# The first six tiles behind three norms, multiplied from rows not yet normalised; a new order of the query part

## The chip, the cores and the metric

The program runs on the eight cores of one Trainium2 chip (trn2). Each core owns 128 of the 1024 token positions and computes 32 positions ahead of them again (the halo), which the convolution and the attention of layer 0 need. Nothing is exchanged between the cores. The metric is the device time of the slowest core in microseconds (us), and the kernel is compared by the median of several runs.

## What is computed

A two-layer decoder trunk with D = 1024, in fp32 accuracy. The part that matters here is the chain of norms and linear layers:

```python
def layer_norm(x, g, b, eps=1e-5):
    mu = jnp.mean(xf, axis=-1, keepdims=True)
    var = jnp.mean(jnp.square(xf - mu), axis=-1, keepdims=True)
    y = (xf - mu) * lax.rsqrt(var + eps)
    return y * g + b

for layer in range(DEPTH):                     # DEPTH = 2, ALPHA = 4 ** 0.25
    y = hybrid_mixer(x, ...) if layer == 0 else conv_module(x, ...)
    x = layer_norm(ALPHA * x + y, norm_mix_g[layer], norm_mix_b[layer])
    f = (jax.nn.silu(x @ w_gate) * (x @ w_up)) @ w_down      # FFN hidden 2816
    x = layer_norm(ALPHA * x + f, norm_ffn_g[layer], norm_ffn_b[layer])
```

`hybrid_mixer` projects x to u, v (a gated MLP), queries, keys and gates, runs a sparse attention, and ends in the product with w_out. `conv_module` is a product with w_in (gate and value), a causal convolution of 31 taps, a layer norm, and a product with w_out. An affine norm in front of a product can be taken apart: with z the row before the norm, W^T(g(z - mu)r + b) = r (W^T(g z) - mu W^T g) + W^T b.

## The kernel before

Activations lie transposed: features on the 128 partitions in eight tiles of 128 (KT = 8), tokens along the free dimension, t = 160 (with the halo) up to norm 1 and the conv input, 128 from the convolution on. A product in fp32 accuracy is made of three passes over bf16-like halves: with hi the fp32r rounding and lo the rest, the stationary hi part of the weights multiplies [hi | lo] of the activations, 2t columns side by side (L650), and the lo part of the weights multiplies the bf16 activations, t columns (L657). ACT later copies the second t columns of a PSUM bank to `half` (L1018, L1252), DVE adds them to the first (L1348, L1658): a *total*. The FFN's banks go round in six, so item n + 6 waits for the total of item n.

Weights stream in chunks of 512 KB, one per output tile (the down layers cut theirs otherwise). SP loads a chunk to a raw buffer (4, later 5 more: L468), ACT casts it to hi (L408) once a slot is free, DVE subtracts to get lo (L419, a *split*), which frees the raw buffer. How far ACT and DVE run ahead in that stream is set by `upto(n)` calls at fixed places of each engine's program: inside the output loops by `linear_ahead`, ahead of and behind a norm by `after(BEHIND[e], ...)`.

There are five norms over the features: e = 0 behind w_out, 1 behind down0, 2 inside the conv module, 3 behind conv_out, 4 behind down1. DVE adds the residual of each output tile (L1574 to L1579), ACT squares it (L1174), PE sums the rows and squares by a product with a constant matrix (L809, L793, L819: the norm's *shares*). Then ACT copies the mean (L1179), DVE subtracts it tile by tile (L1510) and makes the reciprocal of the deviation (L1541), multiplies (L1515), ACT applies g and b twice, to `act_r` hi (L1193) and to `res` (L1198), and DVE makes act_r lo (L1521). During norms 0, 1, 2 and 3 PE runs 32 filler products each on `ident_b` (L524, `stay_busy`) between its waits. Behind the norm the first six items run side by side, all six at k = 0, then all at k = 1 (`linear(*six)`), so that PE can follow the norm tile by tile. Behind norms 1 and 3 ACT loads another function table (L1200, Sigmoid or Silu) before its next casts.

In the query part PE makes the last tiles of gv, then q (4 tiles), gates and u (4 tiles); DVE totals q_f, makes the scaled halves of the queries, `qs_m` for own tokens and `qs_h` for the halo, hi by ACT (L1086) and rest by DVE (L1370), then totals u; the first logits (L722) wait for all eight halves.

## Time and profile before

| | |
|---|---|
| median of 3 runs (lowest, highest) | 553.33 us (551.33, 556.74) |
| the profiled execution | 553.08 us |
| its span on core 1, the slowest | 551.1 us (all cores 546.2 to 551.1) |
| busy in the span: PE, DVE, ACT | 93%, 79%, 68% |
| mean granted TensorE clock of the cores | 0.983 to 0.992 |
| weights and inputs read | 108.26 MB, 198 GB/s over the span |

The span runs from the first to the last instruction of the slowest core; the remaining 2.0 us lie around it. The profile's lines name an operation by engine, the kernel's line, and output <- inputs. The stages of the span: projections and query part to 122 us, attention to 192, w_out to 210, norm 0, the first FFN (gate and up from 228, down from 306), norm 1 at 336, the convolution from 353, conv_out to 427, norm 3, the second FFN from 441, its down layer to 541, and norm 4.

### The profile page before, as it was taken

The numbers are of one execution on the slowest core, as the hardware profiler recorded it, in microseconds if no ns is written. First come the engines' busy times: TensorE is split into PE (matmuls) and PEld (weight loads), VectorE is DVE, ScalarE is ACT, GpSimd is POOL, SyncE is SP. The second block draws the span as 40 slices with busy tenths as digits, with TensorE's granted clock in tenths as the row PEclk, the third lists the DMA queues.
The fourth block names the chain that finished last, engine by engine and source line by source line (L and its number), as shares of the span: only waits on it lengthen the run. The fifth ranks groups of instructions, "written<-read, shape, count | busy, mean of one in ns | idle before, by whom it ended". The sixth has DMA issues, their size and how long they took to land.

```text
span 551.1 us, 12066 instructions; the slowest of 8 cores (546.2 to 551.1 us)
## 1 busy us (share of the span) xinstructions
PE 513.8 (93%) x4692; PEld 451.9 (82%) x4692; DVE 433.1 (79%) x811; ACT 376.4 (68%) x715; POOL 31.5 (6%) x85
## 2 busy tenths in 40 slices
PE   7999999969999997999999998999889889997994
PEld 6557898756676786999999997999879789996893
DVE  4753423558999788999997997899847899998795
ACT  4553324467888667899888675975648879988753
POOL 2110000151100001000000001100000100000000
PEclk9999999999999999999999999999999989999898
DMA  8980457589422069699998696477602099999951
GB/s 230 334 221 0 150 119 120 152 154 170 136 78 70 9 181 318 191 318 334 340 297 266 187 318 237 156 256 206 186 3 78 5 296 336 339 323 325 310 173 38
DMA packets 39844, 109.64 MB, mean 199 GB/s; under 512 B 3667, under 2 KB 14803, under 8 KB 39619
## 3 DMA queue, kind: packets, MB, share of 16 engines
q1 hardware_dynamic: 39040, 106.41, 63.4%
q0 software_dynamic: 640, 2.09, 1.8%
q8 instruction: 37, 0.61, 0.4%
q10 hardware_dynamic: 108, 0.38, 0.2%
q14 instruction: 19, 0.16, 0.1%
HBM read 108.26 MB, written 0.60 MB: 198 GB/s over the span
## 4 chain that ended last, share of the span: by engine, by line
PE 55%; DVE 23%; DMA 9%; issue 7%; ACT 6%; POOL 0%; ACTq 0%; SPq 0%; DVEq 0%
PE ps L650 19%; PE ps L657 9%; DVE w_lo L419 6%; PE ps L556 4%; DMA late_raw<-in_weights 4%; PE ps L584 4%; DVE late_lo L419 3%; PE ps L763 3%; PE ps L749 3%; DMA w_raw<-in_weights 3%; DVE tap_w L1478 2%; PE ps L566 2%; PE ps L590 2%; DMA onehot<-in_bucket_onehot 2%; ACT w_hi L408 1%
## 5 line engine op out<-in xcount | busy, mean ns | idle before, releaser
L419 DVE TENSOR_TENSOR w_lo<-w_raw,w_hi 128x1024 bf16<-128x1024 f32 x62 | 75.5, 1232 | 20.4 <-ACT w_hi L408 20.2
L408 ACT CAST w_hi<-w_raw 128x1024 fp32r<-128x1024 f32 (+1 forms) x64 | 65.2, 1033 | 8.9 <-DMA w_raw<-in_weights 8.5
L650 PE MATMUL ps<-act_r,w_hi 128*128 128x320 f32 (+1 forms) x336 | 60.2, 317 | 2.0 <-DVE q_f L1350 2.0
L419 DVE TENSOR_TENSOR w_lo<-late_raw,w_hi 128x1024 bf16<-128x1024 f32 x47 | 56.8, 1220 | 5.5 <-ACT w_hi L408 5.3
L650 PEld LDWEIGHTS ps<-act_r,w_hi 128*128 128x128 f32 (+1 forms) x336 | 49.7, 186 | 3.0 <-DVE q_f L1350 2.4
L408 ACT CAST w_hi<-late_raw 128x1024 fp32r<-128x1024 f32 x47 | 48.5, 1043 | 3.2 <-DMA late_raw<-in_weights 3.2
L419 DVE TENSOR_TENSOR late_lo<-late_raw,late_hi 128x1024 bf16<-128x1024 f32 x41 | 49.5, 1220 | 0.1
L408 ACT CAST late_hi<-late_raw 128x1024 fp32r<-128x1024 f32 x41 | 42.3, 1043 | 1.4 <-DMA late_raw<-in_weights 1.4
L650 PE MATMUL ps<-act_r,late_hi 128*128 128x320 f32 x216 | 40.3, 320 | 1.6 <-DVE act_r L1531 0.9
L419 DVE TENSOR_TENSOR late_lo<-w_raw,late_hi 128x1024 bf16<-128x1024 f32 x31 | 37.5, 1220 | 0.6 <-ACT late_hi L408 0.4
L650 PE MATMUL ps<-h_r,w_hi 128*128 128x320 f32 (+1 forms) x192 | 31.2, 302 | 4.6 <-ACT w_hi L408 3.6
L650 PEld LDWEIGHTS ps<-act_r,late_hi 128*128 128x128 f32 x216 | 32.3, 188 | 3.0 <-issue 1.6
L650 PE MATMUL ps<-act_r_m,w_hi 128*128 128x256 f32 x216 | 32.3, 291 | 1.5 <-DVE act_r_m L1521 1.1
L556 PE MATMUL ps<-x_r,w_hi 128*128 128x512 f32 (+1 forms) x128 | 30.8, 390 | 2.3 <-DVE x_r L415 1.7
L650 PE MATMUL ps<-act_r_m,late_hi 128*128 128x256 f32 x200 | 31.7, 299 | 1.1 <-DVE sum_f L1658 0.8
L556 PEld LDWEIGHTS ps<-x_r,w_hi 128*128 128x128 f32 x128 | 23.1, 188 | 10.8 <-DVE x_r L415 4.5
L408 ACT CAST late_hi<-w_raw 128x1024 fp32r<-128x1024 f32 x31 | 31.9, 1042 | 0.0
L650 PEld LDWEIGHTS ps<-h_r,w_hi 128*128 128x128 f32 x192 | 27.0, 188 | 5.6 <-ACT w_hi L408 4.3
L865 PE MATMUL ps<-rep,tap_w 128*64 128x128 f32 x512 | 29.7, 273 | 1.8 <-DVE conv_y L1607 1.8
L865 PEld LDWEIGHTS ps<-rep,tap_w 128*64 128x64 f32 x512 | 27.8, 136 | 2.9 <-issue 2.0
L657 PE MATMUL ps<-act_b,w_lo 128*128 128x160 bf16 (+1 forms) x336 | 29.5, 234 | 0.0
L650 PEld LDWEIGHTS ps<-act_r_m,w_hi 128*128 128x128 f32 x216 | 27.6, 190 | 2.0 <-issue 1.5
(248 smaller groups left out, 1109.7 us busy)
## 6 DMA issues: line engine op xcount, KB each, us to landing
w_raw<-in_weights SPq DMA_DIRECT2D x94, 512.0 KB, 6.7
late_raw<-in_weights SPq DMA_DIRECT2D x88, 512.0 KB, 6.7
nbias<-bias_scratch SPq DMA_DIRECT2D x6, 512.0 KB, 12.0
...
```

The costliest lines, as they stand in the source:

```text
L408: nc.scalar.copy(out, raw).then_inc(hi_done, 1)
L419: e.tensor_tensor(lo_part(c, 0, c.cols), raw, hi_part(c, 0, c.cols), ALU.subtract).then_inc(c.lo[0], 1)
L556: nc.tensor.matmul(ps[:, banks[h], 0:n], hi_part(c, k * P, (k + 1) * P), x_r[:, x, k, t0 + h * n:t0 + (h + 1) * n], start=(k == 0 and x == ...
L566: last = nc.tensor.matmul(ps[:, banks[h], 0:n], lo_part(c, k * P, (k + 1) * P), x_b[:, k, t0 + h * n:t0 + (h + 1) * n], start=False, stop= ...
L584: nc.tensor.matmul(out, x_r[:, x, k, t * P:(t + 1) * P], hi_part(c, *cut), start=(k == 0 and x == 0), stop=False)
L590: last = nc.tensor.matmul(out, x_b[:, k, t * P:(t + 1) * P], lo_part(c, *cut), start=False, stop=(k == KT - 1))
L650: nc.tensor.matmul(ps[0:m, b, 0:2 * t], hi_part(c, o_, o_ + m), x(k)[0], start=(k == 0), stop=False)
L657: last = nc.tensor.matmul(ps[0:m, b, 0:t], lo_part(c, o_, o_ + m), x(k)[1], start=False, stop=(k == tiles - 1))
L749: last = nc.tensor.transpose(ps[0:w, b, j * P:(j + 1) * P], probs[:, u % 2, c0:c0 + w], ident[:])
L763: last = nc.tensor.matmul(ps[at % 2 * DH:(at % 2 + 1) * DH, b, 0:P], v, probs_t[0:w, gi % 3, j * P:(j + 1) * P], start=(at < 2), stop=(at ...
L865: last = nc.tensor.matmul(taps_sum(c)[g * BAND:(g + 1) * BAND], tap_w[:, c % TAP_SLOTS, g, j, :], rep[:, c, g, at:at + TM], start=(j == 0) ...
L1478: nc.vector.tensor_tensor(tap_w[:, c % TAP_SLOTS, g], tap_cols[:, c, g].unsqueeze(2).broadcast_to(shape), band[:].unsqueeze(1).broadcast_t ...
```

## The change

Three things change together.

**Early tiles at norms 0, 1 and 3** (`EARLY_NORMS`). While the output tiles come in, ACT makes from each not yet normalised row z the products g z: the hi part in fp32r and a bf16 copy (`early_parts`, two activations per tile), and DVE the rest of hi (`early_rest`). Two columns, g and b themselves, are appended, so that the product gives W^T g and W^T b as well: 2(t + 2) = 324 or 260 columns. PE runs five items for k = 0 to 3, then the norm's shares, then k = 4 to 7, then the sixth item alone, then the 48 lo products of all six (`early_products`). The fillers of these norms are gone. DVE corrects the totals with mean and deviation in `fixed`. The copies and totals of the first two pairs stand inside the norm's loop, after k = 4 and k = 7 (`EARLY_AT`). The activation behind them takes W^T b as its bias.

```diff
+        def fixed(e, f):
+            t, x = NORM_T[e], sum_f[:, (2 * f) % 4:(2 * f) % 4 + 2, :]
...
+                ins = nc.vector.scalar_tensor_tensor(out=x[:, n, 0:t], in0=mean[:, 0:t], scalar=x[:, n, t:t + 1], in1=x[:, n, 0:t],
+                                                     op0=ALU.mult, op1=ALU.subtract)
...
+            nc.vector.scalar_tensor_tensor(out=x[:, :, 0:t], in0=x[:, :, 0:t], scalar=-1.0,
+                                           in1=rstd[:, 0:t].unsqueeze(1).broadcast_to([P, 2, t]),
+                                           op0=ALU.mult, op1=ALU.mult).then_inc(pre_fixed, 1)
...
         def norm(e):
             t = NORM_T[e]
+            if e in EARLY_NORMS:
+                early_rest(e, KT - 1)
+                upto(after(BEHIND[e], AT_ONCE - 1), dve)
             dve.wait_ge(ln_mean, 2 * e + 1)
```
```diff
+            for k in range(KT):
+                if k == 4:
+                    norm_squares(e)
+                pe.wait_ge(pre_lo, early_count(e, k + 1))
...
+                for item in items[:-1]:
+                    product(item, k)
```
```diff
+        def early_parts(e, k):
+            t, g = NORM_T[e], col("norm_g", NORM_PARAM[e] * KT + k)
+            nc.scalar.mul(pre_hl(t, k)[:, 0, 0:t], norm_tile(e, k), g).then_inc(pre_hi, 1)
+            nc.scalar.mul(pre_b[t][:, k, 0:t], norm_tile(e, k), g).then_inc(pre_bf, 1)
```

On PE, from the last w_out item (an item is 8 hi and 8 lo products) through norm 0, before:

```order
L650 MATMUL ps<-cat_r,w_hi 128x320 x8
L657 MATMUL ps<-cat_b,w_lo 128x160 x8
L809 MATMUL ps<-res,mean_w 128x160 x2
L819 MATMUL ps<-sq_sum,mean_w 128x160
L793 MATMUL ps<-square,mean_w 128x160 x2
L809 MATMUL ps<-res,mean_w 128x160
L793 MATMUL ps<-square,mean_w 128x160
L524 MATMUL ps<-ident_b 128x128 x32
L650 MATMUL ps<-act_r,late_hi_89 128x320
L650 MATMUL ps<-act_r,late_hi_91 128x320
```

and in the changed kernel, where pre_tap and pre_rest hold g z:

```order
L707 MATMUL ps<-cat_r,w_hi 128x320 x8
L714 MATMUL ps<-cat_b,w_lo 128x160 x8
L867 MATMUL ps<-res,mean_w 128x160 x2
L925 MATMUL ps<-pre_tap_137,late_hi_89 128x324
L925 MATMUL ps<-pre_tap_137,w_hi 128x324 x4
L925 MATMUL ps<-pre_tap_137,late_hi_89 128x324
L925 MATMUL ps<-pre_tap_137,w_hi 128x324 x4
L925 MATMUL ps<-pre_tap_137,late_hi_89 128x324
L925 MATMUL ps<-pre_tap_137,w_hi 128x324 x4
L925 MATMUL ps<-pre_tap_137,late_hi_89 128x324
L925 MATMUL ps<-pre_tap_137,w_hi 128x324 x4
L877 MATMUL ps<-sq_sum,mean_w 128x160
L851 MATMUL ps<-square,mean_w 128x160 x2
```

The squares' shares (sq_sum and square) stand behind the products of five items for four values of k (two rows per k); the fillers are gone.

**Splits move.** The lo splits of the first six items now stand ahead of the norm on DVE, and all hi casts ahead of the mean on ACT. On DVE, from the end of conv_out into norm 3, before:

```order
L1574 TENSOR_TENSOR res<-res,ps 128x128
L1576 SCALAR_TENSOR_TENSOR res<-ps,cols,res 128x128
L1510 TENSOR_TENSOR res<-res,mean 128x128
L1537 TENSOR_TENSOR rstd<-ps,rstd 128x128
L1510 TENSOR_TENSOR res<-res,mean 128x128 x2
L1541 RECIPROCAL rstd<-rstd 128x128
```

and behind the norm's loop:

```order
L1521 TENSOR_TENSOR act_r_m<-res,act_r_m 128x128 x3
L419 TENSOR_TENSOR w_lo<-late_raw,w_hi 128x1024 x3
L419 TENSOR_TENSOR w_lo<-w_raw,w_hi 128x1024
L419 TENSOR_TENSOR late_lo_94<-w_raw,late_hi_93 128x1024
L1658 TENSOR_TENSOR sum_f<-ps,half 128x2x128
L419 TENSOR_TENSOR late_lo_96<-w_raw,late_hi_95 128x1024
L1667 TENSOR_TENSOR h_f<-sum_f,silu_f 128x128
```

In the changed kernel the same two places:

```order
L1784 TENSOR_TENSOR res<-res,ps 128x128
L1786 SCALAR_TENSOR_TENSOR res<-ps,cols,res 128x128
L1668 SCALAR_TENSOR_TENSOR pre_rest_91<-res,cols,pre_rest_91 128x128 x2
L433 TENSOR_TENSOR w_lo<-late_raw,w_hi 128x1024 x3
L433 TENSOR_TENSOR w_lo<-w_raw,w_hi 128x1024
L1718 TENSOR_TENSOR res<-res,mean 128x128
L1745 TENSOR_TENSOR rstd<-ps,rstd 128x128
L1718 TENSOR_TENSOR res<-res,mean 128x128 x2
L1749 RECIPROCAL rstd<-rstd 128x128
```

and behind the loop:

```order
L1729 TENSOR_TENSOR act_r_m<-res,act_r_m 128x128 x2
L433 TENSOR_TENSOR w_lo<-w_raw,w_hi 128x1024
L1698 SCALAR_TENSOR_TENSOR sum_f<-mean,sum_f 128x128 x2
L1704 SCALAR_TENSOR_TENSOR sum_f<-sum_f,rstd 128x2x128
L433 TENSOR_TENSOR late_lo_96<-w_raw,late_hi_95 128x1024
L1877 SCALAR_TENSOR_TENSOR h_f<-sum_f,silu_f 128x128
L433 TENSOR_TENSOR late_lo_98<-w_raw,late_hi_97 128x1024
L1698 SCALAR_TENSOR_TENSOR sum_f<-mean,sum_f 128x128 x2
L1704 SCALAR_TENSOR_TENSOR sum_f<-sum_f,rstd 128x2x128
L433 TENSOR_TENSOR late_lo_100<-late_raw,late_hi_99 128x1024
```

Four splits moved from behind the norm to ahead of it; two operations with mean and one with rstd per pair came in behind it. At norm 0 two splits move so. In down0 three splits that stood behind norm 1 now come between the sums of output tiles 6 and 7. One late slot (hi and lo of a chunk) and the last slot of the tap weights make room for the new tiles (`LATE_SLOTS` 5 to 4).

**The query part.** The last gv tile is multiplied chunk by chunk and frees its four slots one at a time (`gv_used`), ACT casts the chunks of q 2 and 3 between the two gelus of v, and `query_parts` puts all of qs_m ahead of qs_h. The logits of a unit wait only for the query halves that they read.

```diff
-        for r in range(2):
-            rows = slice(r * DH, (r + 1) * DH)
-            for cut, dst in ((slice(0, TM), qs_m), (slice(TM, TX), qs_h)):
+        for cut, dst in ((slice(0, TM), qs_m), (slice(TM, TX), qs_h)):
+            for r in range(2):
+                rows = slice(r * DH, (r + 1) * DH)
...
+            if u < G + 1:
+                pe.wait_ge(q_lo, 8 if halo else 2 * (g % 2) + 2)
```

On DVE, before (w_lo is a split, ISA the first adds of bias and mask):

```order
L419 TENSOR_TENSOR w_lo<-w_raw,w_hi 128x1024
L1350 SCALAR_TENSOR_TENSOR q_f<-ps,half 128x160 x2
L419 TENSOR_TENSOR w_lo<-w_raw,w_hi 128x1024
L1350 SCALAR_TENSOR_TENSOR q_f<-ps,half 128x160
L1348 TENSOR_TENSOR g_sum<-ps,half 24x160
L1370 TENSOR_TENSOR qs_m<-q_f,qs_m 64x4x128 x2
L1370 TENSOR_TENSOR qs_h<-q_f,qs_h 64x4x32 x2
L1370 TENSOR_TENSOR qs_m<-q_f,qs_m 64x4x128 x2
L1370 TENSOR_TENSOR qs_h<-q_f,qs_h 64x4x32 x2
L1348 TENSOR_TENSOR u_f<-ps,half 128x160 x4
L1389 ISA probs,low<-ps,nbias 128x1024
```

and in the changed kernel:

```order
L433 TENSOR_TENSOR w_lo<-w_raw,w_hi 128x1024
L1491 SCALAR_TENSOR_TENSOR q_f<-ps,half 128x160 x3
L1489 TENSOR_TENSOR g_sum<-ps,half 24x160
L1517 TENSOR_TENSOR qs_m<-q_f,qs_m 64x4x128 x2
L433 TENSOR_TENSOR w_lo<-w_raw,w_hi 128x1024
L1489 TENSOR_TENSOR u_f<-ps,half 128x160 x2
L1517 TENSOR_TENSOR qs_m<-q_f,qs_m 64x4x128 x2
L1489 TENSOR_TENSOR u_f<-ps,half 128x160 x2
L1541 ISA probs,low<-ps,nbias 128x1024
```

The qs_h rests are gone from this piece; in the changed kernel they stand behind the six ISA rows of the first unit. The split of u's last chunk stands behind the first two qs_m rests, and the first two u totals ahead of the other two.

## Rows read from the trace of the kernel before

**Rows 1.** Windows: length, busy PE, PEld, DVE, ACT, POOL (instructions), PEclk, DMA share, GB/s
```profile
120.00:123.00 3.00, 0.91 (x5) 0.76 (x6) 2.43 (x8) 1.41 (x7) 2.84 (x9) 1.00 0.94 151
123.00:126.50 3.50, 3.49 (x11) 2.42 (x10) 2.68 (x9) 3.29 (x9) 2.02 (x9) 0.52 0.84 149
228.00:293.00 65.00, 65.00 (x584) 61.31 (x582) 62.85 (x89) 56.51 (x97) 0.00 (x0) 1.00 0.98 317
353.00:397.00 44.00, 42.16 (x559) 39.18 (x560) 42.58 (x68) 29.76 (x67) 0.00 (x0) 1.00 0.72 225
411.00:427.00 16.00, 15.56 (x156) 14.86 (x156) 12.39 (x39) 13.85 (x28) 2.05 (x7) 1.00 0.22 68
427.00:441.00 14.00, 11.80 (x121) 10.53 (x120) 11.81 (x33) 11.16 (x25) 2.57 (x8) 1.00 0.03 5
441.00:488.00 47.00, 45.64 (x482) 43.96 (x483) 47.00 (x69) 40.80 (x74) 0.00 (x0) 0.96 1.00 327
488.00:512.00 24.00, 19.38 (x188) 18.05 (x186) 21.42 (x33) 20.38 (x36) 0.00 (x0) 1.00 0.99 318
```

**Rows 2.** Waits of PE from 100 to 128 us; then DVE's timeline there
```profile
PE ps L697 <- DVE u_f L1348: 2.1, 1, 2.1
PE ps L650 <- DVE q_f L1350: 2.0, 2, 1.2
...
118.77 0.60 DVE L1370 TENSOR_TENSOR qs_h<-q_f,qs_h 64x128 fp32r<-64x128 f32 x2
...
123.84 1.23 DVE L1389 CUSTOM_DVE_ANT_1 probs<-ps,nbias 128x1024 f32<-128x1024 f32 x1 [0.71 <-PE ps L722]
```

**Rows 3.** Timeline of DVE at norm 0: start, length, line, operation, idle before
```profile
211.27 0.32 DVE L1579 TENSOR_TENSOR res<-res,ps 128x160 f32<-128x160 f32 x1
...
212.84 0.33 DVE L1510 TENSOR_TENSOR res<-res,mean 128x160 f32<-128x160 f32 x1 [1.24 <-ACT mean L1179]
...
222.62 1.21 DVE L419 TENSOR_TENSOR w_lo<-late_raw,w_hi 128x1024 bf16<-128x1024 f32 x1
...
226.24 0.49 DVE L1658 TENSOR_TENSOR sum_f<-ps,half 128x320 f32<-128x320 f32 x1
...
235.93 0.48 DVE L1658 TENSOR_TENSOR sum_f<-ps,half 128x320 f32<-128x320 f32 x1
```

**Rows 4.** Timeline of PE behind norm 0
```profile
236.56 1.42 PE L650 MATMUL ps<-act_r,late_hi 128*128 128x320 f32 x8
...
238.34 1.42 PE L650 MATMUL ps<-act_r,late_hi 128*128 128x320 f32 x8
...
239.60 0.73 PE L657 MATMUL ps<-act_b,late_lo 128*128 128x160 bf16 x8
```

**Rows 5.** Timeline of DVE around norm 1
```profile
336.04 0.32 DVE L1574 TENSOR_TENSOR res<-res,ps 128x160 f32<-128x160 f32 x1 [1.75 <-PE ps L657]
...
347.83 3.48 DVE L419 TENSOR_TENSOR w_lo<-w_raw,w_hi 128x1024 bf16<-128x1024 f32 x3
...
363.33 2.35 DVE L1478 TENSOR_TENSOR tap_w<-tap_cols,band 128x1024 f32<-128x1024 f32 x2
```

**Rows 6.** Timeline of DVE around norm 3
```profile
428.47 0.29 DVE L1510 TENSOR_TENSOR res<-res,mean 128x128 f32<-128x128 f32 x1 [0.88 <-ACT mean L1179]
...
437.44 3.48 DVE L419 TENSOR_TENSOR w_lo<-late_raw,w_hi 128x1024 bf16<-128x1024 f32 x3
...
452.06 0.42 DVE L1658 TENSOR_TENSOR sum_f<-ps,half 128x256 f32<-128x256 f32 x1
```

**Rows 7.** Timeline of ACT at norm 3
```profile
430.75 0.49 ACT L1193 ACTIVATE act_r_m<-res,cols 128x128 fp32r<-128x128 f32 x1 [1.34 <-DVE res L1515]
...
436.54 0.48 ACT L1198 ACTIVATE res<-res,cols 128x128 f32<-128x128 f32 x1
...
437.04 1.28 ACT L1200 ACT_TABLE_LOAD   x1
...
438.33 0.20 ACT L1200 ACTIVATE table<-eps 128x1 f32<-128x1 f32 x1
```

More of the change, by code:

```diff
@@ L80 @@
 LATE_RAWS = 5
-LATE_SLOTS = 5
+LATE_SLOTS = 4
+PRE_TAP = 6
 AHEAD = 1
@@ L575, in tensor_program, with token_major_by_chunk @@
         keys(3)
+        def token_major_by_chunk(cs, t, out, n, per):
+            for j, c in enumerate(cs):
+                for part in range(3):
+                    for k in range(j * per, (j + 1) * per):
+                        cut = ((k % per) * n, (k % per + 1) * n)
+                        x, w = (x_r[:, part, k, t * P:(t + 1) * P], hi_part(c, *cut)) if part < 2 else (
+                            x_b[:, k, t * P:(t + 1) * P], lo_part(c, *cut))
+                        last = nc.tensor.matmul(out, x, w, start=(k == 0 and part == 0), stop=(k == KT - 1 and part == 2))
+                last.then_inc(gv_used, 1)
+            return last
         def token_major(cs, t, out, n, per):
@@ L1420, in vector_program @@
         adds(0, 0, 1, 2)
+        for n in range(4, 8):
+            query_rest(n)
         dve.wait_ge(gt_out, 1 + G)
@@ new lines, in early_total, with sums, total_pair @@
+        def early_total(e, c):
+            if e == 1:
+                sums(c)
+            else:
+                total_pair(e // 3, c)
+        def sums(c):
+            for n, name in enumerate(("conv_gate", "conv_value")):
+                total((name, c), sum_f[:, (2 * c + n) % 4, 0:width((name, c))])
+        def total_pair(layer, f):
+            item = (f"gate{layer}", f)
+            w, s, b = width(item), COPY[item], lin_bank[item]
+            dve.wait_ge(lo_out, s + 2)
+            nc.vector.tensor_tensor(sum_f[:, (2 * f) % 4:(2 * f) % 4 + 2, 0:w], ps[:, b:b + 2, 0:w],
+                                    half[:, half_at(s):half_at(s) + 2, 0:w], ALU.add).then_inc(sum_done, 2)
```

275 lines of the change are left out of this document (206 added, 69 removed).

## The prediction

> **What bounds the kernel now.** The page's first part names TensorE (PE) the busiest engine, before VectorE (DVE) and ScalarE (ACT). That is a mean over stages with different limits, so the table of windows is the view to read [rows 1]. Behind norm 0 (228 to 293 us) PE is busy 65.00 of 65 us and DVE 62.85: PE sets the pace, DVE has 3% to spare. Behind norm 1 (353 to 397) DVE is busy 42.58 of 44 and PE 42.16. Behind norm 3 (441 to 488) DVE is busy 47.00 of 47.00 and PE 45.64: there DVE sets the pace, and whatever is added to DVE is added to the time. From 512 us PE runs on without a gap; it starts there when DVE has made the last hidden rows, so a delay of DVE's behind norm 3 arrives at the end.
>
> Next, the norms themselves, by the timeline of each engine. Until the first normalised rows are ready, PE has only shares of the norm and fillers. So there is a hole on PE for the change to fill. But look who makes the rows: DVE sums tile 7 at 211.27, waits 1.24 us for ACT's mean, starts the norm at 212.84, is done with the rows at 222.62, where its splits go on, and reaches the first total of the FFN at 226.24 [rows 3]. At norm 3 the first mean subtraction stands at 428.47 and the first split behind the norm at 437.44 [rows 6]. DVE has almost no idle time in this chain beyond the wait for the mean.
>
> **The change, part by part**, against the profiled execution of 553.08 us (span 551.1, 2.0 us around it; the median of the runs is 553.33, so 0.25 may be added).
>
> *Query part.* PE waits 2.1 us for u_f and 2.0 us in two pieces for q_f [rows 2]. In both, DVE stands behind the query rests or behind a split whose cast comes late. Casting chunks as the last gv tile frees them and moving the split take the second; making only the qs_m rests ahead of the u totals takes the first. The four qs_h rests (0.60 us per two [rows 2]) move behind the first adds, where PE does not wait for them, but 1.2 us of DVE then stand ahead of the gates. Against that the u totals move up by as much. I take the two waits, **-4.1 us**: at least 2 (the chunks there also wait for landings), at most 5 (the first adds, at 123.84, could come that much earlier).
>
> *Norm 0, PE's side.* One item, from 236.56 to 238.34, takes 1.78 us; its 8 hi products take (239.60 - 238.34)/8 = 0.158 each [rows 4]. 20 early hi products now stand ahead of the squares' shares: 3.2 us before the mean can be formed. ACT has two more activations per output tile; sixteen of this kind have a pitch of (436.54 - 430.75)/15 = 0.386 [rows 7], so the last tile adds 0.8 before the mean. Two early rests (nearest: a two-input operation of this width, 0.32 long [rows 3], about 0.25 apart) add 0.5. The norm starts on DVE 4.5 later, at 217.3. The six tiles end near 224.3, earlier than before.
>
> *Norm 0, DVE's side.* Two pair totals stand in the norm's loop, of which ACT's pace hides most: last rows at 227.5 instead of 222.7 (+4.8). From there to the fourth total took 13.2 us (to 235.93 [rows 3]). Three corrections are added. None is in this trace; each is two 160-wide operations (0.24 to 0.35) and one 320-wide (bounds 0.40 and 0.49, the pair total [rows 3]), 0.9 to 1.2; I take 1.05 because they depend on each other, 3.15 together. Two totals (0.9) and two splits (2.3) are gone from the stretch: 13.1 us, so the fourth total lies at 240.6. The banks go round in six: item 13 waits for that total, then ends at 240.9 + 1.8 = 242.7 instead of 239.60 + 0.73 = 240.3 [rows 4]. Behind it PE is again the slower engine. **+2.2 us**; -2.4 if DVE holds PE nowhere and PE keeps half its start of some 4.7 us (224.3 to 227.5 it waits for rows), +3 if a correction costs 1.3.
>
> *Norm 1.* Three splits (3.48 [rows 5]) now stand ahead of tile 7's sums, where DVE had 1.75 of idle time [rows 5]: +1.7; seven early rests +1.9; the norm's tail on ACT and the last rest +0.3: the norm starts 3.9 later. Four more 160-wide totals in its loop: +1.0. The three splits behind the norm are gone: -3.4. But they covered something: ACT loads a table for 1.28 us after its last norm operation (the same load as at norm 3 [rows 7]) and only then casts, and DVE's next split needs that cast. DVE has nothing else in line: 1.28 for the load and about 1.1 for the cast behind it, +2.4. Three corrections of 1.15 (two tiny adds more): +3.4. Totals and a 0.7 wait gone: -1.7. That is +5.6 at the tap weights (363.33 [rows 5]); DVE's 1.4 idle us from 353 to 397 take back some of it: **+5.0 us**, between 1.1 (no bare wait, corrections at 0.9) and 6. PE's earlier tiles bring nothing, as PE then waits for DVE.
>
> *Norm 3.* ACT idled 2.15 of the 16 us of the window 411 to 427 [rows 1]; it gets 16 activations, 6.2 us, and one more idle us at the mean: the last rests come 3.0 later. Four splits, 3.48 for three [rows 6] and 1.1, move ahead of the norm, into the 0.9 of its wait: +3.6 more. The norm starts 6.6 later, at 435.05. Loop totals +0.3; bare wait behind the table load 2.2 (DVE free at 444.3, ACT's first cast ends near 446.5); three corrections +3.0; four splits -4.5; two totals -0.7. The fourth total moves from 452.06 [rows 6] by 6.9. DVE idles 2.6 of 24 us from 488 to 512 [rows 1], of which I give back 0.6: **+6.3 us**, between 2.3 and 8. Four raw buffers come free some 6 us earlier and fill a stretch in which the DMA share is 0.03 (427 to 441 [rows 1]), but DVE's work and not the landings is what the casts wait for later.
>
> The rule that speaks on the table load: ACT's next operation starts right as the load of 1.28 us ends (437.04 to 438.33) [rows 7]. The Trainium skill (ScalarE: Activation LUTs, What ACT_TABLE_LOAD costs) gives 1283 ns plus a drain of about 1380; by it each bare wait, an estimate from that page, would be 1.4 longer and the sum 2.8 higher, 565.3, inside the forecast's own range.
>
> *At nothing:* one late slot less (hi weights are cast ahead of PE in every full window; bare, it would cost ACT's cast of 1.0 per item), two more columns per product (4 of 320, 1.3% of six items), the small column copies (below 0.3 on ACT, which waits there). The 96 fillers are a rival's matter.
>
> Sum: -4.1 + 2.2 + 5.0 + 6.3 = +9.4; 553.08 + 9.4 = **562.5 us**.
>
> **The rivals.** *A, faster:* DVE holds PE nowhere behind norm 0, and DVE's early splits fall into its waits for the mean. PE then keeps its whole start of 4.7 at norm 0, norms 1 and 3 cost nothing: 553.08 - 4.1 - 4.7 = 544.3. For it: three to four splits per norm leave the line behind it, and DVE idles 0.9 to 1.8 at each. Against: 47.00 of 47.00. It decides from where the fourth FFN total comes no later than 235.93 and 452.06.
>
> *B, no change:* every term at its low bound, -4.1 - 2.4 + 1.1 + 2.3 = -3.1, 550.0. For it: bounds lean together, since all hang on the corrections and on how bare the table loads are.
>
> *C, the clock:* without fillers PE stands still at three norms. In 120 to 123 us PE was busy 0.91 of 3.00, and in the 3.5 us behind it the granted clock was 0.52, near the lower level of 1.2 GHz [rows 1]: about 3.5/2 = 1.7 us lost. Three such drops on top of the sum give 562.5 + 5.1 = 567.6. Against: PE now has early tiles in most of the hole.
>
> **How the numbers follow.** The forecast (its own range is 557 to 568) 0.45, A 0.25, B 0.20, C 0.10. The range of 8 in 10 runs from 545, which takes in B and half of A, to 569, past C. Faster by over 1% (about what a measurement of this kernel can tell from no change) is A: 0.25. Within 1%: B and a sliver of the forecast, 0.25. Slower: 0.50.
>
> **What would show it.** Query: no waits for q_f and u_f, first adds near 119. Norm 0: 4.5 us more from tile 7's sum to the first mean subtraction; PE waits for a bank before item 13. Norms 1 and 3: an idle time of over 2 us before DVE's first split behind the norm, released by an ACT cast; corrections near 1.05; the fourth total 6 to 7 late beside tile 7's sums. Clock: whether it falls in the first us behind a norm. The forecast is wrong if the distance from the last norm sum to the fourth total has not grown in any FFN stage.

## The result and the profile after

| | before | after |
|---|---|---|
| median of 6 runs, us | 554.79 (551.33 to 558.19) | 587.78 (574.78 to 616.59) |
| ratio, with its 95% interval | | 1.0375 (1.0315 to 1.0435) |
| profiled execution, us | 553.08 | 587.20 |
| spans of its cores, us | 546.2 to 551.1 | 566.9 to 585.5 |

The changed kernel is slower by 3.7%, some 20.8 us; the forecast was +9.4. The ratio leaves out four of the six executions, in which one die ran over 1% longer than the other at a lower clock, which is why it lies below the ratio of the medians. The list of cores of the changed kernel (core, span, mean granted clock of TensorE):

```profile
core 0: 585.5 us, clock 0.885
...
core 2: 571.2 us, clock 0.936
...
core 4: 566.9 us, clock 0.965
```

Before, all eight cores have clocks from 0.983 to 0.992. So two things have to be told apart: what the change costs on a core at full clock (core 4), and what the clock adds. All readings of after below are core 4's unless another is named. Its windows, in the columns of [rows 1]:

```profile
123.00:126.50 3.50, 0.45 (x4) 0.18 (x3) 3.16 (x12) 1.09 (x4) 1.53 (x6) 1.00 0.78 87
228.00:293.00 65.00, 63.69 (x546) 59.64 (x546) 64.06 (x94) 55.97 (x96) 0.00 (x0) 0.95 0.91 295
353.00:397.00 44.00, 37.70 (x444) 35.03 (x446) 39.57 (x76) 30.20 (x63) 0.97 (x3) 0.92 0.54 166
444.00:458.00 14.00, 6.38 (x76) 6.18 (x75) 9.51 (x31) 10.37 (x23) 2.57 (x8) 0.80 0.35 121
```

In the window from 123 to 126.5 the clock stands at 1.00, but PE is busy only 0.45 of the 3.5 us; the fall of the clock has moved behind it (128.1 to 131.5 us here, and 123.8 to 130.7 on core 1, twice as long as before). From 353 to 397 PE and DVE are both busy less than in [rows 1], and behind norm 3 there is now a window (444 to 458) in which PE is busy 6.38 of 14 us.

**The query part** (start, length, operation, idle time before). DVE's timeline of after, which answers to [rows 2]:

```profile
119.96 1.23 DVE L1541 CUSTOM_DVE_ANT_1 probs<-ps,nbias 128x1024 f32<-128x1024 f32 x1 [0.77 <-PE ps L781]
...
122.00 1.65 DVE L1517 TENSOR_TENSOR qs_h<-q_f,qs_h 64x128 fp32r<-64x128 f32 x4
...
125.39 0.81 DVE L1553 TENSOR_SCALAR probs<-probs,inv,gates_m 128x1024 f32<-128x1024 f32 x1
```

The first adds come at 119.96, and on the mean over the eight cores at 118.4, against 122.5 before: the forecast's 4 us are there. PE's waits for u_f and q_f are gone. But the four qs_h rests (1.65 us) stand ahead of the gates, and the gates ahead of the probabilities that PE's transposes read.

**Norm 0.** DVE, answering to [rows 3]:

```profile
213.13 0.32 DVE L1789 TENSOR_TENSOR res<-res,ps 128x160 f32<-128x160 f32 x1
...
216.14 0.33 DVE L1718 TENSOR_TENSOR res<-res,mean 128x160 f32<-128x160 f32 x1 [0.44 <-ACT mean L1310]
...
223.38 0.50 DVE L1686 TENSOR_TENSOR sum_f<-ps,half 128x324 f32<-128x324 f32 x1 [1.22 <-ACT half L1305]
...
227.14 0.50 DVE L1686 TENSOR_TENSOR sum_f<-ps,half 128x324 f32<-128x324 f32 x1 [1.50 <-ACT half L1305]
...
241.38 0.48 DVE L1686 TENSOR_TENSOR sum_f<-ps,half 128x320 f32<-128x320 f32 x1
```

and PE there, answering to [rows 4]:

```profile
223.93 1.58 PE L707 MATMUL ps<-act_r,w_hi 128*128 128x320 f32 x5 [0.27 <-DVE sum_f L1686]
...
227.92 0.90 PE L707 MATMUL ps<-act_r,w_hi 128*128 128x320 f32 x2 [1.81 <-DVE act_r L1729]
...
241.92 1.44 PE L707 MATMUL ps<-act_r,w_hi 128*128 128x320 f32 x8 [0.84 <-DVE sum_f L1686]
```

Tile 7's sum to the first mean subtraction takes 3.01 us where it took 1.57 (on cores 2, 3 and 7 it is 4.5 to 4.6). The two totals inside the norm's loop each make DVE wait for ACT's copy, 1.22 and 1.50 us. From the norm's start to the fourth total it is 25.24 us, before 23.09. PE, whose seventh item starts at 223.93, stops 1.81 us for rows, and at 241.92 it waits 0.84 for the total that frees the bank.

**Norm 1.** DVE, answering to [rows 5]:

```profile
345.00 0.33 DVE L1718 TENSOR_TENSOR res<-res,mean 128x160 f32<-128x160 f32 x1
...
358.28 1.23 DVE L433 TENSOR_TENSOR w_lo<-late_raw,w_hi 128x1024 bf16<-128x1024 f32 x1 [1.61 <-ACT w_hi L422]
...
359.67 0.15 DVE L1695 TENSOR_TENSOR sum_f<-sum_f,cols 128x1 f32<-128x1 f32 x1
...
360.51 0.49 DVE L1704 SCALAR_TENSOR_TENSOR sum_f<-sum_f,rstd 128x320 f32<-128x320 f32 x1
...
373.19 2.35 DVE L1632 TENSOR_TENSOR tap_w<-tap_cols,band 128x1024 f32<-128x1024 f32 x2
```

From the norm's start to the first tap weights behind it: 28.19 us, before (338.04 to 363.33) 25.3.

**Norm 3.** DVE, answering to [rows 6]:

```profile
440.43 3.49 DVE L433 TENSOR_TENSOR w_lo<-late_raw,w_hi 128x1024 bf16<-128x1024 f32 x3
...
444.97 0.29 DVE L1718 TENSOR_TENSOR res<-res,mean 128x128 f32<-128x128 f32 x1
...
457.38 1.23 DVE L433 TENSOR_TENSOR w_lo<-w_raw,w_hi 128x1024 bf16<-128x1024 f32 x1 [1.55 <-ACT w_hi L422]
458.52 0.61 DVE L1698 SCALAR_TENSOR_TENSOR sum_f<-mean,sum_f 128x128 f32<-128x128 f32 x2
459.17 0.43 DVE L1704 SCALAR_TENSOR_TENSOR sum_f<-sum_f,rstd 128x256 f32<-128x256 f32 x1
...
470.15 0.42 DVE L1686 TENSOR_TENSOR sum_f<-ps,half 128x256 f32<-128x256 f32 x1
```

and ACT, answering to [rows 7]:

```profile
454.92 1.28 ACT L1333 ACT_TABLE_LOAD   x1
456.21 0.20 ACT L1333 ACTIVATE table<-eps 128x1 f32<-128x1 f32 x1
456.32 1.03 ACT L422 CAST w_hi<-w_raw 128x1024 fp32r<-128x1024 f32 x1
```

Norm 3 starts right behind the four splits moved ahead of it (440.43 to 445.0). Behind it DVE waits 1.55 us for the cast, which waits for the table load of 1.28. PE's list of waits over 444 to 470 us (in all, times, longest):

```profile
PE ps L707 <- ACT w_hi L422: 7.6, 1, 7.6
```

and over 345 to 362 us:

```profile
PE ps L707 <- ACT w_hi L422: 6.0, 1, 6.0
```

So the early products fill PE's time up to the norm, and then PE stands still for 7.6 and 6.0 us, because the first chunk of the seventh item is cast by ACT only behind the norm's rows and the table load.

**The clock.** Two cores of after (core 0, then core 2), windows in the same columns:

```profile
260.00:280.00 20.00, 20.00 (x160) 18.93 (x159) 16.76 (x24) 14.61 (x26) 0.00 (x0) 0.81 0.96 312
500.00:520.00 20.00, 20.00 (x193) 19.47 (x193) 20.00 (x31) 18.27 (x33) 0.00 (x0) 0.81 1.00 340
```

```profile
260.00:280.00 20.00, 20.00 (x184) 18.88 (x183) 20.00 (x30) 18.45 (x32) 0.00 (x0) 1.00 1.00 330
```

At a granted clock of 0.81 PE is busy all the time and gets through 160 matmuls from 260 to 280 us where core 2 at 1.00 gets through 184. Here PE sets the pace, and such a stretch costs time. Cores 0 and 1 have it from 238 to 400 us, but for one fall to the lower level, and again from 479 to 581; cores 2, 3, 6 and 7 have it from 465 or 466 to 567 or 568; cores 4 and 5 never. From the start of norm 0 to the start of norm 1 cores 0 and 1 take 142.7 us and the other six 128.9: the first stretch costs 13.8 us, and it is what makes this execution 587 us and not 575. From the fourth total behind norm 3 to the end a core with the stretch takes 102.0 us, core 4 96.7 and core 5 99.7.

### The profile page after: what moved, and what is told of

It reads as the page before. It is cut to its first block, busy times and chain, and to the rows that moved or that the text cites. A ratio compares the mean times of both kernels' runs of the same rounds, so it can differ in the third digit from the quotient of the medians.

```text
span 585.5 us, 11989 instructions; the slowest of 8 cores (566.9 to 585.5 us)
## 1 busy us (share of the span) xinstructions
PE 544.9 (93%) x4593; PEld 483.4 (83%) x4596; DVE 450.0 (77%) x874; ACT 392.4 (67%) x772; POOL 29.1 (5%) x85
## 4 chain that ended last, share of the span: by engine, by line
PE 65%; DVE 20%; ACT 8%; issue 4%; DMA 2%; SPq 0%; ACTq 0%; DVEq 0%
PE ps L707 26%; PE ps L714 12%; DVE w_lo L433 5%; PE ps L598 4%; PE ps L638 3%; PE ps L808 3%; DVE late_lo L433 3%; PE ps L822 3%; PE ps L608 2%; DMA late_raw<-in_x_t 2%; DVE tap_w L1632 2%; ACT res L1329 2%; PE ps L644 2%; ACT w_hi L422 1%; PE ps L867 1%
## 5 line engine op out<-in xcount | busy, mean ns | idle before, releaser
L433 DVE TENSOR_TENSOR w_lo<-w_raw,w_hi 128x1024 bf16<-128x1024 f32 x71 | 85.8, 1221 | 18.6 <-ACT w_hi L422 18.2
L422 ACT CAST w_hi<-w_raw 128x1024 fp32r<-128x1024 f32 (+1 forms) x73 | 74.3, 1035 | 3.3 <-DMA w_raw<-in_weights 1.8
L707 PE MATMUL ps<-act_r_m,w_hi 128*128 128x256 f32 x216 | 36.2, 316 | 9.5 <-ACT w_hi L422 7.8
L707 PE MATMUL ps<-h_r,w_hi 128*128 128x320 f32 (+1 forms) x224 | 42.0, 324 | 0.0
L707 PEld LDWEIGHTS ps<-h_r,w_hi 128*128 128x128 f32 x224 | 36.8, 220 | 0.2 <-DVE h_r L1868 0.2
L707 PE MATMUL ps<-act_r,late_hi 128*128 128x320 f32 x160 | 31.7, 347 | 0.0
L1224 ACT COPY probs_t<-ps 128x512 f32<-128x512 f32 (+1 forms) x38 | 19.5, 516 | 15.9 <-PE ps L808 15.6
L808 PE MATMUL ps<-ident,probs 128*128 128x128 f32 (+1 forms) x138 | 25.0, 302 | 4.1 <-DVE probs L1553 4.0
L1277 ACT ACTIVATE square<-res 128x160 f32<-128x160 f32 (+1 forms) x32 | 10.3, 322 | 25.7 <-DVE res L1789 23.0
L707 PE MATMUL ps<-act_r_m,late_hi 128*128 128x256 f32 x152 | 26.5, 316 | 0.8 <-DVE sum_f L1686 0.5
## 6 DMA issues: line engine op xcount, KB each, us to landing
late_raw<-in_x_t SPq DMA_DIRECT2D x5, 512.0 KB, 14.3
nbias_late<-bias_scratch SPq DMA_DIRECT2D x2, 512.0 KB, 17.9
```

What stands on the lines that cost most here:

```text
L422: nc.scalar.copy(out, raw).then_inc(hi_done, 1)
L433: e.tensor_tensor(lo_part(c, 0, c.cols), raw, hi_part(c, 0, c.cols), ALU.subtract).then_inc(c.lo[0], 1)
L707: nc.tensor.matmul(ps[0:m, b, 0:2 * t], hi_part(c, o_, o_ + m), x(k)[0], start=(k == 0), stop=False)
L808: last = nc.tensor.transpose(ps[0:w, b, j * P:(j + 1) * P], probs[:, u % 2, c0:c0 + w], ident[:])
L1224: last = nc.scalar.copy(probs_t[:, gi % 3, 0:full * P], ps[:, 4 + gi % 2, 0:full * P])
```

## The experiments

Each time is a median; the ratio is to the kernel before on the same chip, with its 95% interval.

**One part at a time.** The list of norms that are treated early is emptied, or cut to one:

```diff
-    EARLY_NORMS = (0, 1, 3,)
+    EARLY_NORMS = ()
```

(and `(0,)`, `(1,)`, `(3,)`).

> Only the query part's new order (and four late slots in place of five); all norms and their fillers as before. By the forecast's step: 4.1 us less than before, ratio 0.993, first adds 4 to 5 us earlier and no waits of PE for q_f and u_f. Rival, from the trace of the changed kernel: the first adds do come 3.9 us earlier (118.0 to 120.0 against 121.9 to 123.8 us), but w_out ends only 1.3 us earlier, so the attention takes most of it back: 1 to 2 us less, ratio 0.997 to 0.998. The granted clock stays at 0.98 to 0.99 in both.

> Early tiles at norm 0 alone, with the new query order. Theory of local waits: against the kernel before, the query part's gain and +2.2 (forecast) to +5 us (what the undisturbed core 4 of the changed kernel shows up to the end of down0); mean clock above 0.98 but for one fall to half behind norm 0 (about -0.003). Theory of the clock: behind this one norm the granted clock stands at 0.81 for 20 us and more on at least two cores of a die, the mean clock of these is 0.93 to 0.97, and the time is 8 us and more above before.

> Early tiles at norm 1 alone, with the new query order. Local waits: query gain and +5.0 (forecast) to +6.1 us (core 4 of the changed kernel), PE idle for 6 us behind the six tiles until ACT's cast behind the table load, one fall of the clock to half there. Theory of the clock: 0.81 for 20 us and more behind the norm on some cores, mean 0.93 to 0.97, time 9 us and more above before.

> Early tiles at norm 3 alone, with the new query order. Local waits: query gain and +6.3 (forecast) to +8 us (core 4 of the changed kernel), PE idle for 7.6 us behind the six tiles, one fall to half. Theory of the clock: 0.81 from there to the end of down1 on some cores, mean 0.93 to 0.97; about 100 us of PE at 0.81 would cost up to 100 x (1/0.81 - 1) = 23 us where PE is the bound, less where DVE is; the time is 12 us and more above before.

| | us | before | ratio |
|---|---|---|---|
| query only | 555.28 | 553.94 | 1.0020 (0.9993 to 1.0046) |
| norm 0 | 559.79 | 553.94 | 1.0110 (1.0069 to 1.0151) |
| norm 1 | 562.56 | 553.94 | 1.0148 (1.0110 to 1.0185) |
| norm 3 | 564.38 | 553.94 | 1.0192 (1.0160 to 1.0223) |

Less the query part's 1.1 us, the norms cost 5.0, 7.1 and 9.5 us. With the query part that is 22.7, and the whole change costs 20.8; each of these numbers is uncertain by some 2 us. But the two are not alike: the whole has cores at 0.81 in every run, and in the compared runs of the parts no core has a mean clock under 0.966. On the mean over the cores at full clock the parts cost 0.1, 6.3, 7.0 and 8.2 us, 21.6 together, and the whole change, in its second set of runs below, 18.9 (568.5 against 549.6). So the parts add up to more than the whole by some 3 us, and where they overlap stays open. Every part is dearer than its term. The query part gained nothing. Core 0 of the kernel with the query part alone, DVE and then PE:

```profile
118.47 1.23 DVE L1541 CUSTOM_DVE_ANT_1 probs<-ps,nbias 128x1024 f32<-128x1024 f32 x1 [0.77 <-PE ps L781]
...
120.51 1.80 DVE L1517 TENSOR_TENSOR qs_h<-q_f,qs_h 64x128 fp32r<-64x128 f32 x4
...
124.07 0.81 DVE L1553 TENSOR_SCALAR probs<-probs,inv,gates_m 128x1024 f32<-128x1024 f32 x1
...
131.10 1.23 DVE L1541 CUSTOM_DVE_ANT_1 probs<-ps,nbias 128x1024 f32<-128x1024 f32 x1 [1.81 <-PE ps L781]
```

```profile
125.03 1.06 PE L808 MATMUL ps<-ident,probs 128*128 128x128 f32 x8 [3.27 <-DVE probs L1553]
```

The first adds stand at 118.47, 4 us early, but behind them PE idles 3.27 us, as the rests and the gates come before the probabilities, and the adds at 131.10 are no earlier than before (131.15 on a core of before whose first adds stood at 121.86). From the first adds to tile 7's sum at norm 0 the mean over the cores is 89.8 us, before 86.9. A second part of the loss lies at norm 0 itself, DVE and ACT of the same core:

```profile
212.01 0.32 DVE L1718 TENSOR_TENSOR res<-res,mean 128x160 f32<-128x160 f32 x1 [3.42 <-ACT mean L1310]
```

```profile
209.50 1.04 ACT L422 CAST w_hi<-w_raw 128x1024 fp32r<-128x1024 f32 x1 [1.57 <-DMA w_raw<-in_weights]
```

ACT's cast waits 1.57 us for a chunk to land, the norm's last squares are queued behind it, and the mean comes 3.42 us after DVE is free (1.24 in [rows 3]). By core this wait ranges from none extra to over 2 us. Earlier work ran into the weights' landing.

**The query part mended.** First the four qs_h rests go behind the first unit, then fillers for PE are added as well:

```diff
         adds(0, 0, 1, 2)
-        for n in range(4, 8):
-            query_rest(n)
...
+            if u == 0:
+                for n in range(4, 8):
+                    query_rest(n)
```

```diff
         logits(1)
+        stay_busy(7, 5 * BUSY)
         turn_group(0, 0)
```

> The query-only kernel with the four rests of qs_h moved behind the adds of unit 2 instead of ahead of the gates. In the query-only trace they take 1.80 us right ahead of the gates and the first scaling, for which PE waits 3.3 us. Theory of the place: 1.5 to 1.8 us less than query-only (ratio to before 0.998 to 1.000), PE's wait at the first transposes about 1.5. Rival (the clock at half falls on the transposes and eats whatever is gained): equal to query-only, 1.002.

> The same, with 40 filler products on PE behind the second unit's logits, where PE stands still. If the fall to half behind that hole costs time (transposes of four take 1.12 us at half against 0.66 us), it goes away or moves onto nothing: another 1.5 us less, ratio to before 0.994 to 0.997. If the attention is bound by VectorE and ScalarE there as well, no difference to the run without fillers.

With the rests late: 552.56 us against 553.59, ratio 0.9987 (0.9966 to 1.0009), and 88.4 us from first adds to tile 7's sum. With the fillers too: 550.91 us, 0.9947 (0.9925 to 0.9969), and 87.3 us. Its windows (core 0), then those of the query part alone (core 0):

```profile
124.00:128.00 4.00, 3.67 (x33) 2.78 (x32) 3.39 (x10) 3.51 (x8) 0.00 (x0) 1.00 1.00 221
128.00:132.00 4.00, 4.00 (x35) 2.62 (x34) 3.76 (x12) 2.24 (x8) 0.73 (x2) 1.00 0.74 157
```

```profile
124.00:128.00 4.00, 2.63 (x20) 2.10 (x20) 3.79 (x11) 2.06 (x3) 0.00 (x0) 0.84 0.78 152
128.00:132.00 4.00, 4.00 (x25) 2.81 (x25) 1.87 (x3) 2.41 (x9) 0.05 (x1) 0.73 0.97 252
```

PE is busy 3.67 of 4 us where it was 2.63, at clock 1.00 where it was 0.84 and then 0.73. This version beats both kernels, by 2.9 us against before: the first adds 3.8 us earlier, 1.0 lost by norm 0. The two edits bring back 1.4 and 1.1 us between the first adds and tile 7's sum (89.8, 88.4, 87.3), which shows both causes. It holds the query part, the rests behind the first unit and the fillers, and no early norm.

**The whole change again, and with PE kept busy at the norms.** The second kernel puts fillers ahead of and inside the seventh item:

```diff
+            if e:
+                for k in range(2, KT):
+                    pe.wait_ge(ln_t, KT * e + k + 1)
+                    stay_busy(7, BUSY)
+                stay_busy(7, 5 * BUSY)
             for k in range(tiles):
+                if e == 0 and k >= 4:
+                    pe.wait_ge(ln_t, k + 1)
+                    stay_busy(7, BUSY if k < KT - 1 else 2 * BUSY)
```

> The changed kernel once more, unchanged, on the chip of the other runs. If its low clock (0.81 over 100 us and more on two to six cores in each of six executions) belongs to the kernel, it is here again: ratio 1.035 to 1.045 and some cores below 0.94. If it belonged to the chip it ran on, the sum of the parts stands alone: query +1.1, norm 0 +5.0, norm 1 +7.1, norm 3 +9.5 us from the single runs, 22.7 us, ratio 1.041, with all cores above 0.955.

> The changed kernel with filler products on PE in the holes behind the early tiles, paced by the norm's rows (88 to 96 per norm, about 6 us), ahead of the seventh item's first product, at norm 0 between its k. Theory of the gap: the fall to half behind each norm goes, which is worth 1 to 3 us per norm, 3 to 6 in all, and if the long stretches at 0.81 begin as the clock comes back from half, they go too. Theory of density: 0.81 comes from how dense PE is, so it stays or grows, and the time does not fall.

Again: 575.44 against 554.80 us, ratio 1.0369 (1.0327 to 1.0412). With fillers: 571.40, 1.0300 (1.0256 to 1.0343). Windows of the whole change, of core 7 behind norms 1 and 3:

```profile
352.00:359.00 7.00, 0.95 (x10) 0.78 (x8) 3.81 (x14) 6.30 (x15) 1.29 (x4) 0.88 0.01 1
449.00:458.00 9.00, 0.21 (x1) 0.24 (x2) 4.71 (x19) 8.21 (x19) 2.26 (x7) 0.72 0.17 54
```

In the same run core 3 stands at 0.81 from 466 to 569 us and has a span of 574.5 us, core 7 of 569.8. With fillers (core 4):

```profile
349.00:359.00 10.00, 9.03 (x140) 8.69 (x138) 6.09 (x22) 9.30 (x21) 2.35 (x7) 1.00 0.03 11
447.00:458.00 11.00, 7.35 (x102) 7.18 (x100) 6.62 (x25) 9.92 (x22) 2.56 (x8) 0.84 0.30 90
500.00:520.00 20.00, 19.56 (x215) 18.77 (x211) 20.00 (x30) 18.02 (x33) 0.00 (x0) 1.00 1.00 338
```

Unfilled, PE is busy 0.95 of 7 us and 0.21 of 9, and in each of the four runs one or two pairs of cores then went on at 0.81. Cores 2 to 5, with such a stretch, took 573.4 us on the mean, the other four 569.5: 3.9 us within one run. With fillers no core of any of the four runs had one (clocks 0.98 to 0.99). The short falls right behind the norms show no price of their own at the landmarks: from norm 0 to norm 1 it is 128.86 us in after and 128.87 with fillers, and from norm 3's start to its fourth total 25.18 in both. There DVE and ACT set the pace. The ratios differ by 1.0369 - 1.0300 = 0.0069, 3.8 us: the long stretches at 0.81 are enough to explain it. The cores at full clock agree: over the four runs they take 568.5 us unfilled and 567.6 filled, so that all else the fillers do is worth 0.9 at most.

**Totals and splits moved.** (Same chip as the last two.) One kernel takes the two pair totals out of the norm's loop, the next also puts the splits back behind the norm:

```diff
-    EARLY_AT = {4: 0, 7: 1}
+    EARLY_AT = {}
```

```diff
                 early_rest(e, KT - 1)
-                upto(after(BEHIND[e], AT_ONCE - 1), dve)
```

> The changed kernel with the copies and totals of the first two pairs behind the norm's loop instead of inside it. In the trace of the change DVE waits 1.22 and 1.50 us (norm 0), 1.33 and 1.40 us (norm 3) for ACT's copy there, and ACT's next activation for DVE. Theory of the round trip: the loop gets 2.7 to 3.3 us shorter at each norm, the copies and totals behind it cost 1 to 1.5 again: 4 to 6 us less over three norms. Forecast's view (the copies are hidden by ACT's pace): no gain, 1 to 3 us more as the totals stand behind the table load.

> As the run with the whole loop, and DVE's splits of the first six items behind the norm again instead of ahead of it. Forecast's step: the splits ahead of norm 3 cost 3.6 us of its start, so it starts 3.6 earlier and nothing is lost in all, as the splits then fill the wait behind the table load (-2.2 there). Rival, from the trace: the mean itself comes only 1.2 us before DVE is through with the splits, since PE has 20 products ahead of the squares; so the norm starts 0.4 to 1.2 us earlier, the splits are paid behind it, and PE's lo products of the early tiles, and with them its next items, come later: within 1% of that run, not faster.

Totals behind the loop: 1.0346 (1.0280 to 1.0412), not told apart from the whole change, though two of its runs had no core at 0.81; from norm 0's start to the fourth total 24.5 us, 0.7 less, at norm 3 24.7, 0.5 less. The norm's loop, from the first mean subtraction to the last rest, is as short as before, 9.86 us at norm 0 and 9.04 at norm 3, where the whole change has 11.97 and 10.86: so the totals inside it are what lengthens it. But they then queue behind it, so that only 0.7 and 0.5 us are gained at the fourth total, and at norm 1 the tap weights come 0.4 later (28.6 us behind the start, not 28.2).

Splits back behind the norm: 582.59 us, 1.0495 (1.0431 to 1.0559), the slowest of all. That time goes to the clock: in each run one pair of cores has a mean clock of 0.92, in the profiled one cores 4 and 5, at 0.81 from 236 to 396 us; they take 142.9 us from norm 0 to norm 1, the others 129.0.

```profile
core 0: 567.3 us, clock 0.967
...
core 4: 581.1 us, clock 0.920
```

The 24 cores at full clock take 569.2 us on the mean, those of the kernel with the splits ahead 568.8. Whether the moved splits bring the low clock on or only met it stays open. PE's waits at norm 3 (core 0, 441 to 470.5 us):

```profile
PE ps L943 <- DVE w_lo L433: 6.0, 1, 6.0
```

Norm 3 does start 2.6 us earlier on most cores, but the early lo products wait 6.0 us for the splits, and with them the totals: the fourth stands 27.2 us behind the start and not 24.7. Ahead of the norm or behind it, the splits cost the same, and the gain that earlier products might have brought is not in reach by moving them.

**What moves the norm's start.** The squares ahead of PE's early products; and the preparation left out (with fillers): the hi copies, bf16 copies and rests of tiles 1 to 7 shrink to one column, and PE's early products all read tile 0's rows, so that part of the computation is missing.

```diff
-                if k == 4:
+                if k == 0:
                     norm_squares(e)
```

```diff
+            w = t if k == 0 else 1
-            nc.scalar.mul(pre_hl(t, k)[:, 0, 0:t], norm_tile(e, k), g).then_inc(pre_hi, 1)
+            nc.scalar.mul(pre_hl(t, k)[:, 0, 0:w], norm_tile(e, k)[:, 0:w], g).then_inc(pre_hi, 1)
```

> The changed kernel with the squares' shares ahead of all early products instead of behind 20 of them. The forecast's step (20 products delay the mean, 3.2 us): norm 0 starts up to 3 us earlier and the kernel is 3 to 5 us faster than the full change. Rival, from the traces: DVE waits only 0.4 to 0.5 us for the mean at norm 0 and none at norm 3, as its own rests and splits reach that far, so the norms start 0.5 us earlier at most and the time stays within 1 us.

> The run without the preparation of tiles 1 to 7 again, beside the kernel before. In the first run's trace the sums of conv_out's last tile came 65.17 us after the first tap weights (65.98 with the preparation, 63.94 before) and norm 3 started at 70.77 (71.81, 65.17). So the preparation is worth about 1 us per norm: ratio 1.030 - 0.005 = 1.025; below 1.015 if it is what starts the norms late.

Squares first: 576.44 us, 1.0418 (1.0378 to 1.0458), not faster. Norm 0 starts 1.5 us earlier behind the first adds (95.7 on the mean, not 97.3) and norm 3 not at all, relative to the tap weights: PE's place for the products is at most a part of what delays norm 0, and nothing of what delays norm 3. It costs elsewhere: the products of the early tiles now wait for the last squares and end later, the totals inside the loop wait for them, and the loop grows to 13.7 us at norm 0 (11.97) and 14.3 at norm 1 (11.7). In three of its four runs no core had a clock under 0.955, and still they took 575 to 577 us: at full clock this order costs 23.7 us against before, the whole change 18.9.

Without the preparation: 571.40 us, 1.0299 (1.0272 to 1.0326), within some 2 us the same as with it; norm 3 starts 1.0 us earlier (70.8 us behind the tap weights, not 71.8; before 65.2), norm 0 1.5 us (95.9 behind the first adds, not 97.4). My 3.0 us for norm 3 had supposed that it adds to the splits; taken away alone it is mostly covered. With the 2.6 of the splits this is 3.6 of the 6.6 us by which norm 3 starts later; no run takes both away, and the rest stays open.

**The corrections.** The three operations of each shrink to one column, so that the outputs are not corrected:

```diff
-                ins = nc.vector.scalar_tensor_tensor(out=x[:, n, 0:t], in0=mean[:, 0:t], ...
+                ins = nc.vector.scalar_tensor_tensor(out=x[:, n, 0:1], in0=mean[:, 0:1], ...
```

> The changed kernel with the corrections of the early totals shrunk to one column each, so that these rows stay uncorrected. A correction takes 1.12 us of DVE in the trace; three per norm are 3.4 us, of which about 2.6 go. If DVE is the bound behind every norm, as the forecast has it for norms 1 and 3: 2.6 us less at each of those, and as much at norm 0 if PE there never catches up: 5 to 8 us less than the full change. If the wait behind the table load or PE bounds instead, under 2 us.

567.83 us, 1.0259 (1.0219 to 1.0299): 6.1 us less than 1.0369 gives. DVE in that kernel (core 4), a shrunk correction:

```profile
456.14 0.34 DVE L1698 SCALAR_TENSOR_TENSOR sum_f<-mean,sum_f 128x1 f32<-128x1 f32 x2
456.52 0.16 DVE L1704 SCALAR_TENSOR_TENSOR sum_f<-sum_f,rstd 128x2 f32<-128x2 f32 x1
```

Even shrunk it takes 0.46 us up to the next operation, against 0.99 for the full one (458.52 to 459.51). By this each correction of norm 3 saves 0.53 us, each of norm 0 0.67 (1.12 to 0.45) and each of norm 1 about 0.7. The landmarks behind the norms moved by as much: 2.0 us from norm 0 to its fourth total, 2.0 from norm 1 to the tap weights, 1.6 from norm 3 to the fourth total (23.6 us, which is before's value). At norm 0 only 0.9 to 1.1 of the 2.0 are left at norm 1. So the corrections lie on the path in full at norms 1 and 3, as forecast, and by half at norm 0: 4.6 us in all. What else the 6.1 holds fits the clock: no core in any of its four runs had a mean under 0.96, so none had a long stretch at 0.81, though PE's hole behind norm 3 was 9.1 us on most cores.

**Everything mended at once**: the whole change with the fillers at the norms, the qs_h rests late and the fillers at the first unit.

> The kernel with all three cures again, beside the kernel before on a chip whose cores are less disturbed: if the parts add up, 1.030 - 0.007 = 1.023; below 1.000 if early tiles win once the clock is held.

571.14 us against 554.89, 1.0295 (1.0263 to 1.0326): not the sum of the two gains. From the first adds to norm 0's start it took 95.0 us on the mean over the cores and not 97.4, so the 2.4 us are there, but the first adds themselves were 1.3 us later in that profile than in the one with fillers at the norms only (119.7 and 118.4). On the mean over the cores it is 1.4 to 1.6 us less than with the fillers at the norms only (566.2, 567.6). Where the rest went stays open.

This kernel and the one without the preparation ran on another chip too, where the kernel before took 571.20 us with cores 0 to 3 at a mean clock of 0.91 to 0.93 in all seven runs. There the kernel with everything mended took 585.70 us, and the same four cores were at 0.92 to 0.93 in all nine runs, fillers and all; every core of the profiled one had stretches at 0.81, and without the preparation (586.27 us) it was the same. Core 2:

```profile
260.00:280.00 20.00, 20.00 (x159) 18.93 (x158) 16.73 (x24) 14.89 (x26) 0.00 (x0) 0.81 0.95 303
```

So keeping PE busy did away with the level 0.81 on two chips, and did not on a third, where the kernel before has lowered clocks as well. No ratio is taken from that chip.

## Why the prediction was wrong

The direction was right, the size was not: +20.8 us, of which +16.6 without the stretches at 0.81, against +9.4, and outside the range. Every term was too low: the query part by 3.9 us, norm 0 by 2.7, norm 1 by 1.2, norm 3 by 0.7, and the clock, put at nothing in the forecast's sum, by 3.9. The steps that failed most are the gain of the first adds, carried to the end, and the two totals in the norm's loop, taken as hidden. Point by point, on cores at full clock:

| term | forecast | measured |
|---|---|---|
| query | -4.1 | -4.0 at the first adds, +3.8 by norm 0: -0.2 (timed +1.1, -0.4 to +2.5) |
| norm 0 | +2.2 | start +4.6, then +0.3: +4.9 (timed 5.0) |
| norm 1 | +5.0 | start +3.4, then +2.9: +6.2 (timed 7.1) |
| norm 3 | +6.3 | start +6.6, then +1.6, of which 0.6 to 1.8 comes back: about +7 (timed 9.5) |
| clock | 0 | +3.9 |

Measured: -0.2 + 4.9 + 6.2 + 7 + 3.9 = 21.8, against 20.8 timed. The four terms without the clock make 17.9, and the cores at full clock took 18.9 us more than before.

**The query term failed** at "1.2 us of DVE then stand ahead of the gates. Against that the u totals move up by as much." I set the rests off against the totals and carried the gain of the first adds to the end. But behind the first adds PE has nothing but the transposes, and these wait for the gates: a wait of 2.1 us in front of the first adds became one of 3.3 behind them, with the clock's fall moved onto it. Moving the rests and filling PE's hole gave the time back. What is left then met ACT's cast that waits for a landing.

**The norm 0 term failed** in the recovery, not in the start. I had 4.5 at the start and it was 4.6, but that agreement is in part luck: only 1.4 to 3.0 of it lies between tile 7's sum and the mean subtraction, where I had all of it; the rest lies ahead of the sum. And of the 3.2 us that I gave to PE's products ahead of the squares, 1.5 came back when the squares went first. Then "two pair totals stand in the norm's loop, of which ACT's pace hides most" and the fourth total 23.3 us behind the start. It was 25.2: each total is a round trip (PE's last product, ACT's copy, DVE's total) in which DVE waits. The loop grew by 2.1 us at norm 0 and 1.8 at norm 3, and I had 0.3 at each; the rest of the way to the fourth total took 13.3 us, and I had 13.1. With the totals taken out the growth is gone, which shows the cause; the net price of having them inside is less, 0.7 and 0.5 us, as they have to be made somewhere. The bank then came free 2 us later than I said, and the 2.3 us of PE's start were gone. (The working of that term gives 242.7 - 240.3 = 2.4, not 2.2.)

**Norm 1**: the mechanism stood, the size was off by 1.2. The loop grew by 1.8 and not 1.0; the bare wait was 1.61 and not 2.4; a correction took 1.3 us (359.67 to 361.00) and not 1.15. I gave back 0.6 us behind the tap weights, which did not come.

**Norm 3**: the start was right at +6.6, but not shown to be so for the reasons given (3.0 for the preparation, 3.6 for the splits): taking away the preparation moved it by 1.0 and moving the splits by 2.6. The corrections were right (0.99 us each), the bare wait was 1.55 and not 2.2, the loop 1.8 and not 0.3.

**The table load.** Such a load stands behind norm 0 too (222.16 us before, 227.05 after), where DVE did not wait for it. At norm 3 ACT's next operation came at 456.21, right as the load of 1.28 us ended, and the cast 0.1 us behind it. By the Trainium skill's rule (ScalarE: Activation LUTs, What ACT_TABLE_LOAD costs) a drain of about 1.38 us would be added: no run here shows it.

**The clock was the wrong rival.** C had three short falls to the lower level for 5.1 us. These came and cost nothing at the landmarks, as DVE set the pace there. What cost 3.9 us is a third level, 0.81, held for 100 us and more where PE sets the pace (13.8 us where it set in behind norm 0). On the chips that the ratios come from it began 3 to 6 us after the clock came back from a fall behind a norm, on pairs of cores, and a pair or more had a low mean clock (0.94 or less) in all ten runs of the whole change, and in none of the eight of the two whole kernels with PE kept busy at the norms; on the other chip the kernel with everything mended had it in nine of nine. The Trainium skill (TensorE: Matmul & The Clock Gate, Part 1) tells of such a level, 13/16 or 1.95 GHz, that takes a whole die once three of its cores run dense matmuls; the value agrees, but in the two profiled runs of the whole change it held pairs of cores, and the kernel before, as dense on eight cores ([rows 1], 65.00 of 65 us), ran at 1.00 there. The change is not needed for it: one of 17 executions of the kernel before (586.40 us) and one of twelve of the query part alone (605.05 us) had a whole die at a mean of 0.81 to 0.93. What sets it off stays open: without the corrections the holes were there and the level was not, and the kernel without the preparation had it on one pair in one of five runs, fillers and all.

Rivals A and B fell at the same place: the distance from the start of a norm to the fourth total grew everywhere, and no bound was at its low end. The bounds themselves were too narrow: the query part, norm 0 and norm 1 came out beyond the dear ends of theirs (-2, +3 and +6 us).
